# Issuing the last up slab's accumulate DMAs before the summed parts of the slab ahead of it, and copying the first up slab's high parts one channel block later

### What does this kernel compute?

```
        h = h + merged @ w_o[l]

        u = rms_norm(h, norm_mlp[l])
        h = h + jnp.square(jax.nn.relu(u @ w_up[l])) @ w_down[l]
```

### What was edited?

Two edits. On POOL, in every group, the `tick` and the three DMAs of up slab 3 are issued after part 0 of slab 2 and no longer after all three parts. On ACT, once in each layer, the two copies of `early_high(layer, 0, 0)` move from ahead of channel block i = 5 to behind block i = 6.

```
-                    late_parts(g, 2, plain + summed)
+                    late_parts(g, 2, plain)
                     early_low(g, 3)
+                    late_parts(g, 2, summed)
                     late_parts(g, 3, plain + summed)
...
                     if i == NT - 3:
                         early_neg(layer, 0, 0)
-                        early_high(layer, 0, 0)
...
                     norm_square(layer, i)
+                    if i == NT - 2:
+                        early_high(layer, 0, 0)
                     if i == NT - 1:
                         early_high(layer, 0, 1)
```

### What did one profiled run look like?

How to read it: one execution, slowest core, us unless ns; L and a number is a source line. 1 busy time by engine, 2 the same in 40 slices (tenths; PEclk the granted TensorE clock), 3 DMA queues, 4 the chain that set the end, 5 groups by cost and what they waited for, 6 DMA issues and landing times.

```text
span 1860.0 us, 34940 instructions
## 1 busy us (share of the span) xinstructions
PE 1801.7 (97%) x13053; PEld 1646.7 (89%) x13053; DVE 1306.7 (70%) x2085; ACT 823.6 (44%) x1745; POOL 1207.7 (65%) x2272
## 2 busy tenths in 40 slices
PE   8999999999998999999999999999999979999999
PEld 8999888889998999999999998887768778889897
DVE  6998988877556665546569989888875565747472
ACT  4135565435335444434521255654452553635260
POOL 3767445647774777767687774355567657767774
PEclk9999999999998999999999999999999989999999
DMA  4222021122324554646432221212133353737362
GB/s 178 91 91 69 24 69 47 46 69 93 138 91 113 137 134 139 159 122 156 145 116 91 91 70 46 69 47 69 45 114 137 106 123 111 181 113 181 111 171 81
DMA packets 39402, 194.54 MB, mean 105 GB/s; under 512 B 4560, under 2 KB 4944, under 8 KB 21600
## 3 DMA queue, kind: packets, MB, share of 16 engines
q1 hardware_dynamic: 21888, 147.01, 22.6%
q0 software_dynamic: 13824, 33.56, 10.2%
q10 hardware_dynamic: 3552, 12.15, 1.7%
HBM read 154.85 MB, written 4.29 MB: 86 GB/s over the span
## 4 chain that ended last, share of the span: by engine, by line
PE 67%; DVE 8%; POOL 8%; ACT 6%; DMA 6%; issue 4%; POOLq 0%; DVEq 0%; ACTq 0%; SPq 0%
PE psum L794 40%; PE psum L936 14%; POOL w_lo L635 3%; DMA w_raw<-w_slabs 3%; POOL w_lo L628 3%; PE psum L1001 2%; PE psum L1033 2%; DMA w_lo<-s 2%; PE psum L950 2%; DVE h L2110 1%; PE psum L891 1%; PE psum L1021 1%; ACT w_hi L1333 1%; ACT e L1351 1%; ACT w_lo L1232 1%
## 5 line engine op out<-in xcount | busy, mean ns | idle before, releaser
L635 POOL TENSOR_TENSOR w_lo<-w_raw,w_hi 128x128 fp32r<-128x128 f32 x1152 | 564.9, 532 | 204.6 <-ACT w_hi L1333 176.5
L794 PE MATMUL psum<-u,w_hi 128*128 128x264 f32 (+1 forms) x2112 | 407.9, 308 | 9.1 <-POOL w_lo L628 5.0
L794 PEld LDWEIGHTS psum<-u,w_hi 128*128 128x128 f32 x2112 | 310.5, 189 | 31.1 <-POOL w_lo L628 6.5
L794 PE MATMUL psum<-hid,w_hi 128*128 128x264 f32 (+1 forms) x1536 | 327.9, 322 | 4.2 <-POOL w_lo L635 4.2
L560 DVE SCALAR_TENSOR_TENSOR psum<-xg,pvec,psum 128x512 f32<-128x512 f32 x440 | 300.9, 749 | 4.6 <-DVE xg L1823 2.2
L936 PE MATMUL psum<-w_hi,u 128*128 128x256 f32 x1536 | 286.3, 286 | 0.1
L794 PEld LDWEIGHTS psum<-hid,w_hi 128*128 128x128 f32 x1536 | 237.1, 188 | 28.5 <-issue 5.8
L794 PE MATMUL psum<-u,w_lo 128*128 128x264 f32 (+1 forms) x1056 | 251.1, 304 | 0.0
L936 PEld LDWEIGHTS psum<-w_hi,u 128*128 128x128 f32 x1536 | 236.4, 189 | 10.7 <-issue 10.3
L628 POOL TENSOR_TENSOR w_lo<-w_raw,w_hi 128x128 fp32r<-128x128 f32 x480 | 237.8, 537 | 2.5
L936 PE MATMUL psum<-w_lo,u 128*128 128x256 f32 x768 | 215.2, 280 | 0.0
(11 more groups left out here) (254 smaller groups left out, 3665.1 us busy)
## 6 DMA issues: line engine op xcount, KB each, us to landing
w_raw<-w_slabs SPq DMA_DIRECT2D x135, 1024.0 KB, 4.9
w_lo<-w_raw POOLq DMA_DIRECT2D x32, 512.0 KB, 5.6
w_lo<-w_raw POOLq DMA_DIRECT2D x32, 256.0 KB, 3.5
w_lo<-s POOLq DMA_DIRECT2D x32, 256.0 KB, 6.6
h<-x_t SPq DMA_DIRECT2D x4, 528.0 KB, 6.9
h<-x_t ACTq DMA_DIRECT2D x1, 2112.0 KB, 9.4
h_spill<-h ACTq DMA_DIRECT2D x8, 264.0 KB, 2.1
h<-h_spill ACTq DMA_DIRECT2D x1, 2112.0 KB, 9.0
```

Source lines behind the costliest of these rows:

```text
L635: last = nc.gpsimd.tensor_tensor(w_lo[:, b, c:c + P], w_raw[:, b, c:c + P], w_hi[:, b, c:c + P], ALU.subtract)
L794: last = nc.tensor.matmul(psum[:, 2 * slot + j, 0:n], w[:, b, cut], src[:, part, kc, at0:at0 + n], start=(kc == 0 and m == 0), stop=(kc == ...
```

### How long did it take before?

| | |
|---|---|
| time, median of 3 (lowest to highest) | 1863.23 us (1861.92 to 1863.99) |
| the profiled execution: its time, its span | 1861.92 us, 1860.0 us |
| PE busy | 1801.7 us (97%) |
| PE weight loads | 1646.7 us (89%) |
| DVE, POOL, ACT busy | 70%, 65%, 44% |
| mean granted clock of TensorE | 0.993 of full |

### Faster or slower?

Run time went up by 2.3%.

The changed kernel takes 1906.4 us (median of 4 executions, 1901.3 to 1908.3) against 1862.8 before (4, 1861.9 to 1864.0): ratio 1.0229, 95% interval 1.0207 to 1.0251. It is 44 us slower, 2.3%; forecast were 1901 us and 1890 to 1914. The profiled execution, which is not among the four, took 1900.8 us with a span of 1899.0, 39.0 more than before; by that execution the sum was to be 1900.4.

The account below looks back on a forecast made before the run. PE, busy 97% of the span, bounds the kernel. 1861.9 us + 45.6 (eight groups, 5.7 each) - 7.1 for ACT's copy = 1900.4, forecast as 1901 us at the median, range 1890 to 1914.

Parts of the forecast that it names:

- The tick stays where it is: POOL, all eight groups: tick and DMAs wait for ACT's w_neg, POOL idle at least 2.90 us before, so they don't move.
- The direct stall: PE at p7 of slab 2: x_lo pieces behind DMA issues delay it 5.15 to 5.3 us, to T (the tick) + 4.95.
- The chain behind `w_ready`: DVE's late sums of slab 3, then ACT and POOL up to the first down slab: 5.4 us later, ending T + 21.4.
- Which path ends last: At each group's first down slab: PE at half clock, ready at T + 21.7, decides over GpSimd's chain at T + 21.4.
- The clock: PE behind each 5 us stall: falls to half, costing 1.8 us for 4 us of it, up to 3; 2.1 taken.
- rival 1: PE's clock behind the holes doesn't fall, 1899 us, or stays low nearly 7 us, 1910; 0.78 together with the forecast.
- Edit 2: ACT's copy moved behind block 6, each layer's first up slab: gains 3.7 and about 3.4 us, -7.1 for both.
- The sum: Whole kernel, profiled execution: 1861.9 + 45.6 for POOL's reorder - 7.1 for ACT's moved copy = 1900.4 us.
- From profile to median: Whole kernel: the profiled execution is 1.3 us below the median of 1863.2, so 1900.4 becomes a forecast of 1901 us.
- Rival 2: Layers' first up slab: moving ACT's copy wins nothing, PE's later start at half clock eats it; 1909 us, chance 0.12.
- rival 4: PE at p7 of slab 2: part 1's pieces hold it only 2 us, not 5; 1872 us, chance 0.04.
- Rival 3: Slab 3's DMAs do come forward if w_neg is up 5 us before p7; 8 us gained, 1848 us, chance 0.04.

Follow-up runs that it names:

- experiment 5: The changed kernel with ACT's early_neg of slab 3 moved ahead of hidden_high(layer, g, 1, 1): 1886.8 us, ratio 1.0131 to the kernel before.
- experiment 3: The kernel before, with only part 2's four x_lo pieces of slab 2 put behind the DMAs, ACT's copy not moved: 1895.3 us, ratio 1.0174.
- experiment 8: The kernel before, with 25, 20 and 25 additional matmuls in PE's holes at each layer's first up slab: 1859.1 us, ratio 0.9983.
- experiment 2: The kernel before with only ACT's copy moved, POOL's order left as it was: 1855.2 us against 1861.6, ratio 0.9975.
- experiment 4: The changed kernel with 40 additional matmuls on PE ahead of p7 of slab 2, result overwritten: 1902.4 us, ratio 1.0213 to the kernel before.
- experiment 6: The kernel before with ACT's copy moved and the 512 KB accumulate DMA (L738) cut in two for every up slab: 1858.2 us, ratio 0.9978.

### Why was the prediction right, and where it was off?

- **The tick stays where it is.** Right: released by ACT in every group, at the same distance from DVE's early sums, and experiment 5 moved it by moving ACT's work. POOL's idle time ahead of it was at least 2.85 us, in layer 2's first group, and not 2.90; the argument doesn't change by it.
- **The direct stall.** Forecast p7 at T + 4.95, part 2 done at T + 6.55. Measured T + 5.00 and, by the late sums' start, T + 6.60 (715.95 - 709.35). The price of pieces behind DMA issues, 2.71 and 4.38 us, was the one that counted.
- **The chain behind `w_ready`.** Right, and shown to be what decides by experiment 3, where the direct stall is 1.70 us and the loss 4.3 per group. Its size was a little short: T + 21.4 forecast, T + 21.97 measured. The term that was off is the late sums themselves: 1.28 us for the first of them and 2.05 to the next instruction, where they had 0.69 and 1.49. They now run beside POOL's pieces of slab 3, which they did not before. No run sets this apart, but the traces go with it without exception: of the 32 first late sums in the kernel before, the 24 that run beside no GpSimd pieces take 0.69 us and the 8 that run beside them 0.87 to 1.28; in the changed kernel 16 take 0.69 and 16 take 0.86 to 1.28, all eight of slab 3 among these. One of the 8 in the kernel before, which could have warned me:

```profile
607.74 1.27 DVE L1980 TENSOR_TENSOR s<-w_raw,s 128x512 f32<-128x512 f32 x1 [3.82 <-POOL x_lo L750]
```

- **Which path ends last.** Here the prediction was wrong: it let PE at half clock decide, at T + 21.7, with the chain in at T + 21.4. The clock falls as forecast, and its cost to PE was about right, but in six of eight groups PE still waits 0.28 to 0.73 us for POOL's low part, so the chain is last: PE is ready there at T + 21.2 to 21.6. By the spacing of the matmuls the half clock lasts 2.4 to 5.7 us behind p7; the longest, with the clock at 0.50 from 906.1 to 911.8, is in the one group whose down slabs start at T + 22.43. No stretch of nearly 7 us, the upper end of my range and of rival 1, was seen there.
- **Edit 2.** Right to a tenth by the marks in the profiles: 3.7 and 3.4 us forecast, 3.68 and 3.44 measured; the clock's part 1.8 and some 1.5, measured 1.71 and 1.45 (experiment 8). By the medians of experiment 2 it is 6.4 us for both.
- **The sum.** 1900.4 for an execution like the profiled one, 1900.8 measured; so close a match is luck. From the tick to the down slabs it is 5.9 to 6.0 us longer in seven groups and 6.4 in one, 48.4 in all, where I had 45.6. Some 2 us came back elsewhere, most of it in layer 2, where the time from one group's tick to the next grew by only 5.3, 5.2 and 5.7 us; why isn't shown.
- **From profile to median.** The median is 5 us above my 1901. Adding only 1.3 us was wrong: the changed kernel's executions lie between 1901.3 and 1908.3 in one set and 1901.7 and 1905.0 in another. The clock isn't the main reason (experiment 4), nor is it the stall: the repeated changed kernel's profile has a span of 1902.1, 3.1 more than the first one's, and its eight stretches from tick to down slabs add up to 175.6 us, 0.4 less. What is, stays open.
- **The rivals.** Rival 2 is out by experiment 2, rival 4 by p7 at T + 5.00. Rival 3 named the right condition: experiment 5 brings `w_neg` 1.9 us forward, and the hole shrinks with it. But it priced its gain wrongly: I gave the DMA's wait 1.0 us per group, and in experiment 6 the down slabs start at most 0.12 us sooner without it.

### What carries over to other kernels?

Before moving work behind a wait in an in-order queue, look for the idle time in front of that wait: if there is any, the waiting instruction can't be brought forward by the move, and the work that is moved behind it loses its cover. Price the move by the last chain that the moved work releases (here a single buffer, `s34`, tied three other engines to it), not by the wait that the bottleneck engine shows. Here taking away a wait of 0.84 us on the busiest engine brought at most 0.12 us at the next common point, since a chain on the other engines, which did not depend on that wait, set it already.

### What did the runs show of the hardware?

- Half clock on the busiest engine can cost nothing: 0.51 against 1.00 over 7 us left the next common point at T + 21.98 (experiment 4).
- It isn't always so: at the layers' first up slab, keeping PE busy through its holes brought 1.71 and 1.45 us, with no useful work added (experiment 8).
- Four of GpSimd's pieces of 128 columns took 1.71 us undisturbed (at 600.85 in the kernel before), 2.71 us behind three DMA issues and 3.07 behind four.
- A DVE addition of 128x512 float32 took 0.69 us with GpSimd not computing, and 0.86 to 1.28 us beside GpSimd's pieces, in all 64 cases of the two kernels' profiles.
